# Moving the chunk mask of an attention stage out of the key and query tiles into a product of its own

**Profile.** The page is one execution under the profiler, slowest core; times in us unless marked ns, Lnnn a source line. Parts: engine busy times, 40 slices in busy tenths (PEclk is TensorE's granted clock), DMA queues, the critical chain, the costliest instruction groups (busy, mean ns, idle before and its releaser), DMA issues.

```text
span 1691.4 us, 25177 instructions
## 1 busy us (share of the span) xinstructions
PE 1655.1 (98%) x9539; PEld 1581.4 (93%) x9539; DVE 823.6 (49%) x969; ACT 633.9 (37%) x765; POOL 283.7 (17%) x253
## 2 busy tenths in 40 slices
PE   7999999999999999999999999999999999999997
PEld 6999999976799999999999999898989888999997
DVE  6444444753355444445444444564646466444332
ACT  5343322354334433224344322333333344444232
POOL 2111122430031111121111022202020212111021
PEclk9999999999999999999999999999999999999999
DMA  5444344540024444345444344647475754444342
GB/s 164 124 124 128 113 120 135 164 152 32 32 75 125 126 129 123 106 128 141 129 130 128 95 125 132 239 161 257 166 253 171 251 182 124 124 124 124 103 120 89
DMA packets 341736, 231.25 MB, mean 137 GB/s; under 512 B 8429, under 2 KB 312634, under 8 KB 341690
## 3 DMA queue, kind: packets, MB, share of 16 engines
q1 hardware_dynamic: 341690, 230.61, 45.5%
HBM read 209.64 MB, written 20.94 MB: 136 GB/s over the span
## 4 chain that ended last, share of the span: by engine, by line
PE 94%; DVE 3%; ACT 1%; DMA 1%; issue 1%; SPq 0%; POOL 0%; DVEq 0%; POOLq 0%; ACTq 0%
PE bank L140 27%; PE bank L142 27%; PE bank L141 26%; PE bank L820 2%; PE bank L1332 1%; PE bank L1334 1%; PE bank L1333 1%; PE bank L841 1%; PE bank L1369 1%; PE bank L1399 1%; DMA RAW<-w_ffn_up_dram 1%; DVE WL L134 1%; PE bank L1440 1%; DVE XL L152 0%; PE bank L1358 0%
## 5 line engine op out<-in xcount | busy, mean ns | idle before, releaser
L140 PE MATMUL bank<-XH,WH 128*128 128x384 f32 x1776 | 600.1, 338 | 5.8 <-DVE XL L152 5.7
L142 PE MATMUL bank<-XH,WL 128*128 128x384 f32 x1776 | 595.3, 335 | 0.0
L141 PE MATMUL bank<-XL,WH 128*128 128x384 f32 x1776 | 595.1, 335 | 0.0
L127 ACT ACTIVATE WH<-RAW 128x2048 fp32r<-128x2048 f32 (+2 forms) x199 | 337.0, 1695 | 622.6 <-PE bank L142 578.8
L134 DVE TENSOR_TENSOR WL<-RAW,WH 128x2048 fp32r<-128x2048 f32 (+2 forms) x199 | 408.2, 2053 | 298.8 <-ACT WH L127 298.5
L140 PEld LDWEIGHTS bank<-XH,WH 128*128 128x128 f32 x1776 | 334.7, 188 | 13.8 <-issue 7.4
L141 PEld LDWEIGHTS bank<-XL,WH 128*128 128x128 f32 x1776 | 335.0, 189 | 1.1
L142 PEld LDWEIGHTS bank<-XH,WL 128*128 128x128 f32 x1776 | 334.8, 188 | 0.0
L140 PE MATMUL bank<-AH,WH 128*128 128x384 f32 x704 | 238.3, 339 | 0.0
L141 PE MATMUL bank<-AL,WH 128*128 128x384 f32 x704 | 237.8, 338 | 0.0
L142 PE MATMUL bank<-AH,WL 128*128 128x384 f32 x704 | 237.8, 338 | 0.0
(11 more groups left out here) (224 smaller groups left out, 1463.5 us busy)
## 6 DMA issues: line engine op xcount, KB each, us to landing
RAW<-w_ffn_gate_dram SPq DMA_DIRECT2D x88, 512.0 KB, 4.0
RAW<-w_ffn_up_dram SPq DMA_DIRECT2D x88, 512.0 KB, 5.2
RAW<-w_ffn_down_dram SPq DMA_DIRECT2D x64, 384.0 KB, 4.0
RAW<-w_ret_in_dram SPq DMA_DIRECT2D x48, 512.0 KB, 4.7
RAW<-w_ffn_down_dram SPq DMA_DIRECT2D x64, 320.0 KB, 3.3
st<-state_ret_dram SPq DMA_DIRECT2D x32, 512.0 KB, 7.2
new_state_sample_dram<-st SPq DMA_DIRECT2D x32, 512.0 KB, 6.2
RAW<-w_ret_out_dram SPq DMA_DIRECT2D x16, 512.0 KB, 4.2
```

The source lines that it names most:

```text
L127: ins = act.activation(dst(WH), src, ACT.Copy)
L140: pe.matmul(ps, wh, xh, start=first, stop=False)
L141: pe.matmul(ps, wh, xl, start=False, stop=False)
L142: return pe.matmul(ps, wl, xh, start=False, stop=last)
```

**Starting point.**

| | before |
|---|---|
| median of three runs | 1696.35 us (1693.2 to 1696.44) |
| the profiled execution | 1693.2 us, its span 1691.4 us |
| TensorE matmuls busy | 1655.1 us (98%) |
| VectorE / ScalarE / GpSimd busy | 823.6 / 633.9 / 283.7 us |
| granted TensorE clock, mean | 0.996 of full |
| prompt heads, 361 to 387 us of the span | TensorE busy 24.95 us of 26.00 |
| chain that ended last | PE 94%, DVE 3%, ACT 1%, DMA 1% |

**Reference program.**

```python
def mla_prompt(h, pos, w_dq, q_norm, w_uq, w_dkv, kv_norm, w_uk, w_uv, w_o):
    ...
    for blk in range(s // QBLK):          # s = 256, QBLK = 128
        q0 = blk * QBLK
        kend = q0 + QBLK
        sc = (jnp.einsum('bqhn,bkhn->bhqk', q_nope[:, q0:kend], k_nope[:, :kend])
              + jnp.einsum('bqhr,bkr->bhqk', q_pe[:, q0:kend], kpe[:, :kend]))
        sc = sc.astype(jnp.float32) * MLA_SCALE
        q_chunk = (q0 + jnp.arange(QBLK)) // CHUNK      # CHUNK = 64
        k_chunk = jnp.arange(kend) // CHUNK
        mask = k_chunk[None, :] <= q_chunk[:, None]
        p = jax.nn.softmax(jnp.where(mask, sc, -jnp.inf), axis=-1).astype(v.dtype)
        outs.append(jnp.einsum('bhqk,bkhv->bqhv', p, v[:, :kend]))
```

**Patch.** The mask becomes a product of its own. Two tiles of one partition hold it: `mask_q` (1 for the first 64 queries of a block, 0 for the others) and `mask_k` (64 times -1e30). In each block of each head a third matmul, of one row, 128 queries and 64 keys, adds it to the last 64 score columns between the two existing products. `qp` and `kpT` shrink to their 64 rotated rows, so the second score product and the transpose of `kpT` work over 64 rows. GpSimd's six memsets give way to three small ones, and its wait for the norm sums is gone.

```diff
--- before.py
+++ after.py
@@ -488,14 +488,15 @@
         HQ = MLA_HEADS * DEC_SEQ
         PAST, NEW = slice(0, PAST_LEN), slice(PAST_LEN, PAST_LEN + P)
         LR = KV_LORA + ROPE
-        MASK_ROW = (ROPE, ROPE + 32)
         with ExitStack() as r:
             mtab = sb("mtab", [P, P + 2 * T], F32, r)
             rot, mcos, msin = mtab[:, 0:P], mtab[:, P:P + T], mtab[:, P + T:P + 2 * T]
+            mask_q = sb("mask_q", [1, P], F32, r)
+            mask_k = sb("mask_k", [1, CHUNK], F32, r)
             qn = sb("qn", [P, MLA_HEADS, T], F32, r)
-            qp = sb("qp", [P, MLA_HEADS, T], F32, r)
+            qp = sb("qp", [ROPE, MLA_HEADS, T], F32, r)
             ckvT = sb("ckvT", [P, KV, T], F32, r)
-            kpT = sb("kpT", [P, T], F32, r)
+            kpT = sb("kpT", [ROPE, T], F32, r)
             tok = sb("tok", [P, TT, LR], F32, r)
             wuk = sb("wuk", [P, KV, D_MODEL], F32, r)
             wuv = sb("wuv", [P, KV, D_MODEL], F32, r)
@@ -707,9 +708,7 @@
                         pe.wait_ge(sem("m_tok"), 1)
                     for k in range(KV):
                         pe.transpose(ps[:, k * P:(k + 1) * P], ckvT[:, k, t * P:(t + 1) * P], ident[:, :])
-                    if t == 0:
-                        pe.wait_ge(sem("m_mask"), 2 + 2 * NP)
-                    pe.transpose(ps[:, KV_LORA:KV_LORA + P], kpT[:, t * P:(t + 1) * P], ident[:, :]).then_inc(sem("m_tok_turned"), 1)
+                    pe.transpose(ps[:, KV_LORA:LR], kpT[:, t * P:(t + 1) * P], ident[0:ROPE, 0:ROPE]).then_inc(sem("m_tok_turned"), 1)
 
                 def keys(h):
                     if h == 0:
@@ -724,6 +723,7 @@
                 def scores(h):
                     pe.wait_ge(sem("m_kn"), h + 1)
                     if h == 0:
+                        pe.wait_ge(sem("m_mask"), 3)
                         pe.wait_ge(sem("m_rope"), 3 + 3 * 4)
                     if h >= 2:
                         pe.wait_ge(sem("m_exp"), 2 * (h - 1))
@@ -732,6 +732,9 @@
                     for blk in range(NP):
                         n, q0 = (blk + 1) * QBLK, blk * QBLK
                         pe.matmul(ps[:, at:at + n], qn[:, h, q0:q0 + QBLK], kn[:, h % 2, 0:n], start=True, stop=False)
+
+                        pe.matmul(ps[:, at + n - CHUNK:at + n], mask_q[:, :], mask_k[:, :], start=False, stop=False,
+                                  skip_group_check=True)
                         mm = pe.matmul(ps[:, at:at + n], qp[:, h, q0:q0 + QBLK], kpT[:, 0:n], start=False, stop=True)
                         at += n
                     mm.then_inc(sem("m_scores"), 1)
@@ -814,7 +817,7 @@
                         pe.wait_ge(sem("m_sexp"), 2 * b)
                     new = slice(SEQ + b * DEC_SEQ, SEQ + (b + 1) * DEC_SEQ)
                     for ps, n, ks in ((up_ps[1], PAST_LEN, [kt[:, b % 2, 0, :], kt[:, b % 2, 1, :], kt[0:ROPE, b % 2, 2, :]]),
-                                      (down_ps[0], DEC_SEQ, [ckvT[:, 0, new], ckvT[:, 1, new], kpT[0:ROPE, new]])):
+                                      (down_ps[0], DEC_SEQ, [ckvT[:, 0, new], ckvT[:, 1, new], kpT[:, new]])):
                         qs = [x.rearrange("p h q -> p (h q)") for x in (lat[:, 0, b, :, :], lat[:, 1, b, :, :], qps[:, b, :, :])]
                         for i in range(3):
                             mm = pe.matmul(ps[:, 0:n], qs[i], ks[i], start=(i == 0), stop=(i == 2))
@@ -1103,16 +1106,10 @@
 
             def pool(self, pool):
                 pool.wait_ge(multiplied, self.c0)
-                pool.wait_ge(sem("acc"), KD * (self.s + 1))
-                pool.memset(qp[ROPE:P, :, :], 0.0).then_inc(sem("m_mask"), 1)
-                pool.memset(kpT[ROPE:P, :], 0.0).then_inc(sem("m_mask"), 1)
-                for blk in range(NP):
-                    row, q0 = MASK_ROW[blk], blk * QBLK
-                    pool.wait_ge(sem("m_mask"), 2 + 2 * blk)
-                    pool.memset(qp[row:row + 1, :, q0:q0 + CHUNK], 1.0).then_inc(sem("m_mask"), 1)
-                    pool.wait_ge(sem("m_mask"), 3 + 2 * blk)
-                    pool.memset(kpT[row:row + 1, q0 + CHUNK:q0 + QBLK], -1e30).then_inc(sem("m_mask"), 1)
-                pool.wait_ge(sem("m_mask"), 2 + 2 * NP)
+                pool.memset(mask_q[:, :], 0.0).then_inc(sem("m_mask"), 1)
+                pool.memset(mask_k[:, :], -1e30).then_inc(sem("m_mask"), 1)
+                pool.wait_ge(sem("m_mask"), 2)
+                pool.memset(mask_q[:, 0:CHUNK], 1.0).then_inc(sem("m_mask"), 1)
                 for name, src, n, total, ready in (("q", cq, KQ, acc_q, 0), ("kv", ckv, KV, acc_kv, KQ)):
                     for t in range(n):
                         pool.wait_ge(sem("m_proj"), ready + t + 1)
@@ -1125,7 +1122,7 @@
                             pool.wait_ge(sem(f"m_sq_{name}"), t)
                             pool.tensor_tensor(total[:, :], total[:, :], sq[:, 0, :], ALU.add).then_inc(sem(f"m_acc_{name}"), 1)
                 for n in range(5):
-                    outs = [(0, qp[0:ROPE, 2 * n - 2, :]), (ROPE, qp[0:ROPE, 2 * n - 1, :])] if n else [(ROPE, kpT[0:ROPE, :])]
+                    outs = [(0, qp[:, 2 * n - 2, :]), (ROPE, qp[:, 2 * n - 1, :])] if n else [(ROPE, kpT[:, :])]
                     if n == 0:
                         pool.wait_ge(sem("mtab_in"), 16)
                     else:
@@ -1138,7 +1135,7 @@
                         pool.tensor_tensor(dst, pe_cos[lo:lo + ROPE, :], pe_sin[lo:lo + ROPE, :], ALU.add)\
                             .then_inc(sem("m_rope"), 1 if len(outs) == 2 else 2)
                 pool.wait_ge(sem("m_rope"), 3 + 3 * 4)
-                pool.tensor_copy(qps[:, :, :, :], qp[0:ROPE, :, SEQ:T].rearrange("p h (b q) -> p b h q", b=DEC_BATCH))\
+                pool.tensor_copy(qps[:, :, :, :], qp[:, :, SEQ:T].rearrange("p h (b q) -> p b h q", b=DEC_BATCH))\
                     .then_inc(sem("m_qps"), 1)
                 for b in range(DEC_BATCH):
                     if b == 0:
```

**Outcome.** Run time went up by 0.66%.

| | before | after |
|---|---|---|
| median | 1695.38 us (1693.2 to 1696.44, 4 runs) | 1707.42 us (1705.24 to 1708.6, 4 runs) |
| ratio, 95% interval | | 1.0066 (1.0055 to 1.0079) |
| the profiled execution | 1693.2 us, span 1691.4 us | 1707.58 us, span 1705.8 us |
| TensorE matmuls busy | 1655.1 us, 9539 instructions | 1670.5 us, 9571 instructions |
| granted TensorE clock, mean | 0.996 | 0.993 |

The change makes the kernel 0.66% slower, 11.2 us by the ratio. The forecast was slower by 7.3 us and 1703.6 us; the measured median lies above the range given (1698.5 to 1706.5).

What follows compares the result with a forecast made beforehand. TensorE was taken to bound the kernel in the eight prompt heads. Mask passes of 3.5 us plus row-count changes of 4.8, less 1.0 of idle time, gave 7.3 us slower: 1703.6 us, range 1698.5 to 1706.5.

Steps and rivals of the forecast that it cites:

- The direction: Whole kernel: slower by 7.3 us, with chances of 0.83 for slower, 0.13 for no change and 0.04 for faster.
- both parts of the mechanism: TensorE in the prompt heads: added one-row mask products, 3.5 us, and changes of row count without weight loads ahead, 4.8 us.
- the price of a change of row count: Score products in the prompt heads, going 128, 1, 64 rows and back: 0.10 us a change, 48 changes, 4.8 us.
- The passes: Mask product per head and query block on TensorE: two float32 passes at 0.11 us each, 32 in all, 3.5 us.
- The idle time: TensorE waits of 0.48 and 0.58 us before the first head's turn and the last mix: take back perhaps 1 us.
- GpSimd's shorter clearing: GpSimd's memsets before the prompt heads: removal worth nothing, as the next instruction waits 2.31 us for a projection anyway.
- The transposes of the three token tiles: TensorE transposes of three token tiles: they lose half their columns, saving under 0.2 us.

**Why the forecast had the direction and missed the size.**

**The direction, and both parts of the mechanism, held.** The forecast was that the mask product adds matmul passes on TensorE, that the products of 128, 1 and 64 rows no longer load their weights ahead, and that both are paid almost in full because TensorE bounds the prompt heads. A steady head (one of the eight, from its first score product to that of the next) went from 3.17 to 4.62 us. With the mask product kept and every product at 128 rows it takes 3.62 us; with 64-row tiles and no mask product 3.90; with a mask product of 64 rows 4.36; with the changed kernel's own matmuls reordered to change row count four times instead of six, 4.28.

**The step that failed: the price of a change of row count.** It was put at 0.10 us, 48 changes, 4.8 us. The runs give (4.62 - 3.62) / 6 = 0.167 us, 8.0 us for all 48, which is the main cause of the slowdown: 8.0 us of row changes beside 3.6 us of mask passes, less 0.7 us that idle time absorbed, are the 10.9 us that the attention stage grew by. The sample scores of the kernel before had shown two prices, both from a 64-row product between neighbours of 128 rows: two passes of 16 columns took 0.32 us where 0.22 would do, 0.10 more, and two of 512 columns took 1.05, which is 0.17 more by the forecast's 0.88 and 0.19 more by the 0.43 us that a 512-column pass takes elsewhere in that trace (sixteen of them from 351.91 to 358.78). The lower one was taken for all.

The heads pay the higher one, and already with 128 columns. A change costs in two places, in the product ahead of it and in the product behind it. The features product (the score product over the 128 unrotated features) over 128 keys, with a change only behind it, holds TensorE 0.31 us instead of 0.22. Over 256 keys, with a change only ahead of it (the kernel with two products swapped), it holds it 0.53 instead of 0.44; with changes on both sides 0.63. So a product of 128 or 256 columns between two changes loses 0.19 to 0.20 us. Around the mask passes of 64 columns the price is less, 0.13 us for the change from 1 row to 64, and so the mean is 0.167.

**The passes were sized rightly.** The forecast took 0.11 us for a pass of 64 columns, though a pass of 128 columns also takes 0.11. Four passes with no change of rows cost 0.45 us a head, 3.6 us in all, and the whole kernel that differs from before by these passes alone was 3.2 us slower (1.0019, 1.0009 to 1.0029). The Trainium skill's page "TensorE: Matmul & The Clock Gate", section "LDWEIGHTS (loading the stationary operand)", has a load take time by columns and not by rows. The traces agree as to rows: the two loads of a product last 0.29 us together with 1 row and with 64, and 0.30 with 128. The whole product is as indifferent: four mask passes cost 0.46 us a head at 64 rows and 0.45 at 128.

**The idle time absorbed less than forecast.** It was put at 1 us, from the two waits of 0.48 and 0.58 us before the first turn (the transposes of a head's probabilities) and the last mix:

```profile
366.26 0.55 PE L746 MATMUL bank<-ident,pr 128*128 128x128 f32 x3 [0.48 <-DVE pr L1051]
...
383.25 0.94 PE L759 MATMUL bank<-prT,val 128*128 128x128 f32 x6 [0.58 <-ACT prT L916]
```

Of 8 x 1.45 = 11.6 us, 10.9 reached the end of the stage: 0.7 us was absorbed. The 0.48 us wait vanished, and by starts it was worth 0.64 (the 256-key product ahead of it took 1.07 us to the next start, from 365.19 to 366.26, instead of 0.43); the one before the last mix stayed at 0.58 us, for it waits for ScalarE's copy of a product that comes later by as much.

The steady head accounts for every kernel measured in the same way, from the first score to the first transpose of the sample cache (29.44 us before):

| kernel | changes a head | mask passes a head | steady head, us | this stage against before, us | by the ratio of times, us |
|---|---|---|---|---|---|
| before | 0 | 0 | 3.17 | | |
| mask product, all at 128 rows | 0 | 4 | 3.62 | +3.1 | +3.2 |
| 64-row tiles, no mask product | 4 | 0 | 3.90 | +5.1 | +5.4 |
| changed, two products swapped | 4 | 4 | 4.28 | +8.2 | +7.8 |
| changed, mask of 64 rows | 4 | 4 | 4.36 | +8.7 | +9.0 |
| changed, at full clock | 6 | 4 | 4.62 | +10.9 | +11.2 and +12.7 |

The last column is (ratio - 1) times 1695 us. The stage alone explains it, within the intervals.

**What a change does.** The Trainium skill's page "TensorEngine Tiling (Array Packing)", under "Key Properties", says that changing the tiling mode drains TensorE. If a change of row count is such a change, the traces fit it: across a change the weight load starts with its own matmul instead of 0.11 us ahead of it, the product ahead of the change holds TensorE 0.09 us longer, and the price of a whole change is 0.13 us (1 row to 64) to 0.20 us (both ends at products of 128 or 256 columns). No run separates the emptying of the array from the load that isn't hidden.

**The clock.** A stretch of 11 us with a mean granted clock of 0.53, in which 9 us stood at 0.50, the lower level of 1.2 GHz, cost 4.6 us in one profiled execution of the changed kernel and was missing there in another. Executions of either kernel with a mean granted clock of 0.996 or more compare as 1693.2 to 1694.1 us before and 1704.65 to 1705.24 after, about 11.3 us apart, which is the stage's 10.9 with little left over. The medians lie 12.0 us apart. The rest may be that more executions of the changed kernel had stretches at the lower clock: 7 of its 33 have a mean of 0.996 or more, against 11 of the 21 of the kernel before in the later comparisons. No run here shows that the change causes them, and this is left open.

**GpSimd's shorter clearing was worth nothing**, as forecast: the GpSimd instruction that follows it starts 282.7 us after the first norm sum's product before (24.35 to 307.04) and 282.6 after (23.32 to 305.95).

**The transposes of the three token tiles** were put at under 0.2 us saved, for their lost columns. But they too are 64-row products between 128-row ones now, six changes that the forecast did not count. From the first transpose of the tiles to the first score it takes 3.64 us (357.41 to 361.05) where it took 3.36 (358.78 to 362.14), although a wait of 0.45 us among them is gone. The stretch ahead of them was 0.3 us shorter in the same trace (334.1 against 334.4 us from the first norm sum's product), for a reason that no run here singles out, so that the first score stands at the same distance in both.

**What to carry to other kernels.**

Where TensorE is the bound, count the changes of row count between neighbouring matmuls and not the rows: empty rows in a product were free here, padding a 64-row or 1-row operand to 128 rows with zeros cost nothing, while each change cost 0.13 to 0.20 us. If the sizes must differ, put equal ones side by side; swapping two products in one of two blocks gave back 2.7 us of 10.9. The mask that rode in unused rows of an existing product was cheaper than each product of its own that was tried. The price of a change must be read from starts, since the busy share hides it, in the products on both sides of it, and from passes of about the width of those in question: 16-column passes showed half the price that passes of 128 to 512 columns have.

**What the runs showed of the hardware beyond that.**

- A float32 pass of 128 weight columns and 64 moving columns costs as much as one of 128 moving columns, 0.11 us; halving the columns saved nothing at this size. It does not show in the mask product alone, whose two passes hold TensorE 0.17 us where a pair of 128 columns holds it 0.22: the missing 0.05 us falls on the product behind it (0.27 instead of 0.22).
- The granted clock fell to 0.50 for about 10 us in one execution, between a matmul that started at 390.55 us at full clock and one at 391.67, with idle time of only 0.58 us between them and matmuls without a break in the 30 us before. In another execution of the same kernel, with the same idle time at the same place, it did not fall there.
